# A three-part transformer program on one core: attention taken one head at a time, and two sums of a modulation placed ahead of the roots of a norm

## The edit

Attention takes a whole head as its unit. A head's three blocks of logits (first queries on first keys, second queries on both) share one PSUM bank. The bias comes first, as one product 384 wide and one of 128; then come the two products of queries and keys. The logits of heads 0 and 1 are issued ahead, and those of head h + 2 ahead of the values of head h. VectorE takes both maxima in one reduction over a buffer of four blocks, one of which holds the constant -1e30, and scales with the two reciprocals of one instruction. ScalarE computes both exponentials of a head, then copies the transposed weights of the head before, 384 wide. In the second modulation ScalarE copies the sums of groups 0 and 1 ahead of the first root, that of group 2 between the roots, and the rest behind the second root.

```diff
@@ -69,7 +69,7 @@
 UNIT_STAGES = [("ada1", 12), ("h1T", 4), ("z", 8), ("dt", 3), ("xbc", 32), ("sc", 24), ("gates", 16), ("xsT", 8),
                ("BT", 2), ("dec", 2), ("ssd", 64), ("sc_out", 8), ("yT", 8), ("ssd_out", 8), ("w_o", 4),
                ("ada2", 12), ("h2T", 4), ("router", 3), ("moe", 6 * 38), ("back", 4), ("a0T", 4), ("f", 3), ("hy_in", 10), ("qkT", 4),
-               ("att", 48), ("pool", 4), ("mix", 4), ("attT", 2), ("hy_out", 4), ("f0T", 4), ("r0T", 4),
+               ("att", 24), ("pool", 4), ("mix", 4), ("attT", 2), ("hy_out", 4), ("f0T", 4), ("r0T", 4),
                ("rw_r", 4), ("rw_k", 4), ("rw_v", 4), ("lw", 1), ("la", 1), ("lg", 2), ("w2", 4), ("a2", 4),
                ("g2", 4), ("L", 4), ("PC", 1), ("artT", 8), ("bT", 4), ("kT", 4), ("rk", 117),
                ("yoT", 4), ("rw_o", 4), ("f1T", 4)]
@@ -520,7 +520,8 @@
         fgate = buf(8, 2)[:, 0:3 * D].rearrange("p (h n) -> p h n", n=3 * P)
         att_tok = tok(buf(9)[:, D:2 * D])
         qT, kTm = feat(buf(10)[:, 0:D]), feat(buf(10)[:, D:2 * D])
-        att_l, att_p, att_pT = (buf(11)[:, 512 * i:512 * (i + 1)].rearrange("p (s n) -> p s n", s=2) for i in range(3))
+        att_l = buf(7)[:, D:2 * D].rearrange("p (s t n) -> p s t n", s=2, t=NT)
+        att_p, att_pT = (buf(11)[:, 768 * i:768 * (i + 1)].rearrange("p (s n) -> p s n", s=2) for i in range(2))
         pooledT, catT = feat(buf(12)[:, 0:D]), feat(buf(13))
         bands = b14.rearrange("p (j g t) -> p j g t", j=NT, g=4)
         pool_w = b15[:, 256:768].rearrange("p (g n) -> p g n", g=4)
@@ -1247,37 +1248,42 @@
                 turn("qkT", i, [src[:, t, (2 * (i % 2) + c) * P:(2 * (i % 2) + c + 1) * P]
                                 for c in range(2) for t in range(NT)])
 
-            def logits(n):
-
-                h, t = n // NT, n % NT
+            def logits(h):
+
                 base, pair = HD * (h % 2), h // 2
-                dst = pb("att", 3 * n)
-                claim(pe, "att", 3 * n)
-                q_h = qT[base:base + HD, pair, tokens(t)]
-                k_h = kTm[base:base + HD, pair, 0:P * (t + 1)]
-                mm = pe.matmul(dst[:, 0:P * (t + 1)], q_h, k_h, start=True, stop=False, skip_group_check=True)
-                if t == 0:
-                    mm = pe.matmul(dst[:, 0:P], le, fgate[:, h, 0:P], start=False, stop=True, skip_group_check=True)
-                else:
-                    pe.matmul(dst[:, 0:P], ones, fgate[:, h, 0:P], start=False, stop=False, skip_group_check=True)
-                    mm = pe.matmul(dst[:, 0:2 * P], le, fgate[:, h, P:3 * P], start=False, stop=True,
-                                   skip_group_check=True)
-                filled(mm, "att", 3 * n)
-
+                dst = pb("att", 3 * h)
+                claim(pe, "att", 3 * h)
+                q_h, k_h = qT[base:base + HD, pair, :], kTm[base:base + HD, pair, :]
+                pe.matmul(dst[:, 0:3 * P], le, fgate[:, h, :], start=True, stop=False, skip_group_check=True)
+                pe.matmul(dst[:, P:2 * P], ones, fgate[:, h, 0:P], start=False, stop=False, skip_group_check=True)
+                pe.matmul(dst[:, 0:P], q_h[:, 0:P], k_h[:, 0:P], start=False, stop=False, skip_group_check=True)
+                mm = pe.matmul(dst[:, P:3 * P], q_h[:, P:2 * P], k_h, start=False, stop=True, skip_group_check=True)
+                filled(mm, "att", 3 * h)
+
+            def turn_weights(h):
+                pe.wait_ge(sem("att_p"), 2 * h + 2)
+                turn("att", 3 * h + 1, [att_p[:, h % 2, k * P:(k + 1) * P] for k in range(3)])
+
+            def attended(h):
+                was_read(pe, "att", 3 * h + 1)
+                claim(pe, "att", 3 * h + 2)
+                cols = slice(h * HD, (h + 1) * HD)
+                for n, (t, k) in enumerate(((0, 0), (1, 0), (1, 1))):
+                    mm = pe.matmul(pb("att", 3 * h + 2)[:, t * HD:(t + 1) * HD], att_pT[:, h % 2, n * P:(n + 1) * P],
+                                   v_tok[:, k, cols], start=(k == 0), stop=(k == t), skip_group_check=True)
+                filled(mm, "att", 3 * h + 2)
+
+            pe.wait_ge(sem("fgate"), 24)
             all_read(pe, "qkT", 4)
-            pe.wait_ge(sem("fgate"), 24)
             logits(0)
-            for n in range(2 * FOX_H):
-                h, t = n // NT, n % NT
-                if n + 1 < 2 * FOX_H:
-                    logits(n + 1)
-                pe.wait_ge(sem("att_p"), n + 1)
-                turn("att", 3 * n + 1, [att_p[:, n % 2, k * P:(k + 1) * P] for k in range(t + 1)])
-                was_read(pe, "att", 3 * n + 1)
-                small_product("att", 3 * n + 2, pb("att", 3 * n + 2)[:, 0:HD],
-                              [(att_pT[:, n % 2, k * P:(k + 1) * P], v_tok[:, k, h * HD:(h + 1) * HD])
-                               for k in range(t + 1)])
-            pe.wait_ge(sem("hy_params_in"), 64)
+            logits(1)
+            turn_weights(0)
+            for h in range(FOX_H):
+                if h + 2 < FOX_H:
+                    logits(h + 2)
+                attended(h)
+                if h + 1 < FOX_H:
+                    turn_weights(h + 1)
             pe.wait_ge(sem("hy_params_in"), 64)
             for g in range(4):
                 small_product("pool", g, pb("pool", g)[:, 0:T],
@@ -1285,7 +1291,7 @@
             all_read(pe, "pool", 4)
             for g in range(4):
                 small_product("mix", g, pb("mix", g)[:, 0:T], [(pool_w[:, g, :], pooledT[:, g, :])])
-            pe.wait_ge(sem("att_out"), 16)
+            was_read(pe, "att", 3 * FOX_H - 1)
             turn_all("attT", att_tok, 4)
             pe.wait_ge(sem("lo_catT"), 1)
             all_read(pe, "attT", 2)
@@ -1683,9 +1689,9 @@
                 y_half(STEPS - 1)
                 round_tiles("hy_in", 0, 1)
 
-            def partial_sums(stage):
-
-                for u in range(6):
+            def partial_sums(stage, first=0, end=6):
+
+                for u in range(first, end):
                     full(act, stage, 2 * u)
                     if u >= 2:
                         full(act, stage, 2 * u - 3)
@@ -1780,9 +1786,11 @@
                 else:
                     round_tile("w_o", j - 5, turn=True)
             round_tile("w_o", 3)
+            partial_sums("ada2", 0, 2)
             root(2)
+            partial_sums("ada2", 2, 3)
             root(2)
-            partial_sums("ada2")
+            partial_sums("ada2", 3)
             round_tiles("moe", 0, 1)
             act.wait_ge(sem("h2_ready"), 1)
             act.dma_start(h2_rows.rearrange("(t p) n -> p t n", p=P), h_tok).then_inc(sem("h2_stored"), 16)
@@ -1823,18 +1831,23 @@
                 step.read(fn(hy[i // 2][:, i % 2, :], pb("hy_in", i), ACT.Sigmoid if i // 2 == 3 else ACT.Copy),
                           "hy_in", i)
             copy_units("qkT", 4, lambda i: buf(10)[:, i * 512:(i + 1) * 512])
-            for n in range(2 * FOX_H):
-                t = n % 2
-                act.wait_ge(sem("att_max"), n + 1)
-                if n >= 2:
-                    full(act, "att", 3 * (n - 2) + 1)
-                w = P * (t + 1)
-                step(fn(att_p[:, n % 2, 0:w], att_l[:, n % 2, 0:w], ACT.Exp, bias=sml("rs", 1, n),
-                        accum_out=sml("sq", 1, n)), "att_p")
-                full(act, "att", 3 * n + 1)
-                if n >= 2:
-                    full(act, "att", 3 * (n - 2) + 2)
-                step.read(fn(att_pT[:, n % 2, 0:w], pb("att", 3 * n + 1)[:, 0:w], ACT.Copy), "att", 3 * n + 1)
+            def turned_weights(h):
+                full(act, "att", 3 * h + 1)
+                if h >= 2:
+                    full(act, "att", 3 * (h - 2) + 2)
+                step.read(fn(att_pT[:, h % 2, :], pb("att", 3 * h + 1)[:, 0:3 * P], ACT.Copy), "att", 3 * h + 1)
+
+            for h in range(FOX_H):
+                act.wait_ge(sem("att_max"), h + 1)
+                if h >= 2:
+                    full(act, "att", 3 * (h - 2) + 1)
+                step(fn(att_p[:, h % 2, 0:P], att_l[:, h % 2, 0, P:2 * P], ACT.Exp, bias=sml("rs", 1, 2 * h),
+                        accum_out=sml("sq", 1, 2 * h)), "att_p")
+                step(fn(att_p[:, h % 2, P:3 * P], att_l[:, h % 2, 1, :], ACT.Exp, bias=sml("rs", 1, 2 * h + 1),
+                        accum_out=sml("sq", 1, 2 * h + 1)), "att_p")
+                if h:
+                    turned_weights(h - 1)
+            turned_weights(FOX_H - 1)
             for g in range(4):
                 full(act, "pool", g)
                 step.read(fn(pooledT[:, g, :], pb("pool", g)[:, 0:T], ACT.Copy), "pool", g)
@@ -2452,28 +2465,35 @@
             rest_of_tiles("hy_in", 8, 9)
             rest_of_tiles("hy_out", 0, 1)
 
-            def attend(n):
-
-                h, t = n // NT, n % NT
-                full(dve, "att", 3 * n + 2)
-                step(dve.reciprocal(sml("ms", 1), sml("sq", 1, n)))
+            def row_max(h):
+
+                full(dve, "att", 3 * h)
+                if h >= 2:
```

(40 more changed lines are left out.)

## What the kernel has to compute

```python
def _forgetting_attention(q, k, v, cum):        # q, k, v: b, 8 heads, 256 tokens, 64
    ...
        logits = (jnp.einsum('bhqd,bhkd->bhqk', q_i, k).astype(jnp.float32) * scale
                  + c_i[..., :, None] - cum[..., None, :])
        causal = key_pos[None, :] <= q_pos[:, None]
        p = jax.nn.softmax(jnp.where(causal, logits, -1e30), axis=-1)
        return jnp.einsum('bhqk,bhkd->bhqd', p.astype(v.dtype), v)

def _fox_pool_mixer(...):
    ...
    log_f = jax.nn.log_sigmoid(f_logit.astype(jnp.float32) + f_bias.astype(jnp.float32))
    cum = jnp.cumsum(log_f, axis=1).transpose(0, 2, 1)
    attn = _forgetting_attention(q, k, v, cum).transpose(0, 2, 1, 3).reshape(b, s, FOX_WIDTH)
    attn = attn * jax.nn.sigmoid(og)
    pool = _multiscale_causal_pool(u, pool_w, pool_scale)
    return jnp.concatenate([attn, pool], axis=-1) @ w_out
```

## The kernel as it stood

| what | before |
|---|---|
| median of three runs | 2043.93 us (2041.96 to 2044.03) |
| profiled execution | 2045.49 us, span 2043.6 us |
| TensorE matmul, busy | 1761.6 us (86%) |
| TensorE weight load, busy | 1242.0 us (61%) |
| VectorE, busy | 907.5 us (44%) |
| ScalarE, busy | 624.9 us (31%) |
| GpSimd, busy | 562.8 us (28%) |
| mean granted TensorE clock | 0.917 |

### One profiled run, no edit

One profiled execution on the slowest core, in us unless ns is written; L12 is line 12 of the kernel. 1 busy time (PEld: TensorE's weight loads), 2 busy tenths in 40 slices (PEclk: granted clock), 3 DMA queues, 4 the chain that ended last, 5 costly groups with the idle time before them and its releaser, 6 DMA issues. The chain is left out here.

```text
span 2043.6 us, 29154 instructions
## 1 busy us (share of the span) xinstructions
PE 1761.6 (86%) x12110; PEld 1242.0 (61%) x12110; DVE 907.5 (44%) x1297; ACT 624.9 (31%) x837; POOL 562.8 (28%) x411
## 2 busy tenths in 40 slices
PE   5989998897778898896699489889997979988998
PEld 1789997794533333332233166568886849867887
DVE  3367625765611111110111655355547765576543
ACT  2454345431211111110111044334434433224442
POOL 0168887200335545463554100000000000400000
PEclk9999999998879999897899787589998988988999
DMA  9545551246499999999888722045553510013552
GB/s 395 195 145 186 186 186 63 79 184 241 195 422 414 398 387 370 396 390 375 334 352 310 298 103 103 0 160 187 186 190 142 191 51 24 4 63 124 185 185 103
DMA packets 71272, 434.29 MB, mean 213 GB/s; under 512 B 24112, under 2 KB 24128, under 8 KB 30064
## 3 DMA queue, kind: packets, MB, share of 16 engines
q0 software_dynamic: 43536, 229.57, 28.2%
q1 hardware_dynamic: 27200, 201.34, 26.5%
q10 hardware_dynamic: 416, 1.66, 0.2%
HBM read 562.49 MB, written 22.02 MB: 286 GB/s over the span
## 5 line engine op out<-in xcount | busy, mean ns | idle before, releaser
L814 PE MATMUL ps<-ring_lo,arena_r 128*128 128x512 f32 x888 | 355.6, 400 | 0.0
L1051 PE MATMUL ps<-arena 128*32 128x512 f32 (+2 forms) x832 | 248.8, 625 | 15.1 <-DMA spare<-in_moe_gu,arena 6.4
L1051 PE MATMUL ps<-ring,arena 128*32 128x512 f32 (+2 forms) x560 | 228.2, 640 | 32.5 <-DMA ring<-in_moe_gu,arena 22.3
L813 PE MATMUL ps<-arena_r 128*128 128x512 f32 x528 | 211.5, 401 | 7.0 <-DVE arena_r L2056 7.0
L851 PE MATMUL ps<-arena_r,ring_lo 128*128 128x256 f32 x768 | 215.2, 280 | 0.0
L815 PE MATMUL ps<-arena_r 128*128 128x512 f32 x528 | 207.6, 393 | 0.0
L814 PEld LDWEIGHTS ps<-ring_lo,arena_r 128*128 128x128 f32 x888 | 171.4, 193 | 35.5
L2030 DVE TENSOR_TENSOR ring_lo<-ring,arena_r 128x2048 fp32r<-128x2048 f32 x66 | 150.7, 2291 | 77.6 <-ACT arena_r L1568 77.5
L2392 DVE SCALAR_TENSOR_TENSOR arena<-ps,arena 128x256 f32<-128x256 f32 x38 | 18.4, 484 | 355.4 <-ACT arena L1673 340.7
L1568 ACT ACTIVATE high<-ring 128x2048 fp32r<-128x2048 f32 x62 | 118.5, 1914 | 134.1 <-PE ps L849 68.7
L631 POOL TENSOR_TENSOR ring_lo<-ring,high 128x2048 fp32r<-128x2048 f32 x28 | 128.4, 4588 | 102.9 <-ACT high L1568 102.9
(11 more groups left out here) (448 smaller groups left out, 3534.6 us busy)
## 6 DMA issues: line engine op xcount, KB each, us to landing
ring<-in_weights SPq DMA_DIRECT2D x183, 1024.0 KB, 4.8
arena<-y_all SPq DMA_DIRECT2D x4, 2048.0 KB, 16.6
arena<-in_b_ada POOLq DMA_DIRECT2D x2, 1536.0 KB, 13.1
arena<-in_ln POOLq DMA_DIRECT2D x2, 1024.0 KB, 4.8
arena<-in_lora POOLq DMA_DIRECT2D x1, 1152.0 KB, 5.4
arena<-in_x POOLq DMA_DIRECT2D x1, 1024.0 KB, 12.4
h_rows<-arena ACTq DMA_DIRECT2D x1, 1024.0 KB, 4.9
arena<-in_bands POOLq DMA_DIRECT2D x1, 1024.0 KB, 12.6
```

The lines of the kernel that those rows point to most:

```text
L813: head = pe.matmul(dst, hi, w, start=start, stop=False, skip_group_check=True)
L814: pe.matmul(dst, hi, rest, start=False, stop=False, skip_group_check=True)
L1051: mm = pe.matmul(pb("moe", mu("gu", i))[at, :], x_cols[:, k, at], gu_w[s % SETS][:, k * 512:(k + 1) * 512], start=(k == 0), stop=(k == KC ...
```

## Timing with the edit

Faster: a run takes 1.5% less time than it did.

The changed kernel took 2014.74 us (median of four runs, 2008.11 to 2016.99), the kernel before 2043.98 us beside it. The ratio is 0.9854, with a 95% interval of 0.9829 to 0.9878. The forecast was 2014 us.

The account below looks back on a forecast made before the run. Second modulation and attention were taken to lie on the path that sets the end: 2043.9 - 7 (modulation) - 21 (attention) - 2 (pool's products) = 2014 us, range 2003 to 2028 us.

Parts of the forecast that it names:

- 13 us less for attention at 1.2 GHz throughout: Attention: the saving expected if the clock stayed at 1.2 GHz for the whole stage, 13 us instead of 21 us.
- The second modulation: Second modulation: two partial sums ahead of the first root remove TensorE's 10.56 us wait; VectorE then bounds it; 7 us less.
- the 1.6 us that were forecast: Second modulation: VectorE's norm was to end about 1.6 us later than before, near 500 us.
- the rival that DMA in the experts eats it: Experts: DMA eats the modulation's freed 7 us; part of the slower case, about 2046 us, chance of slower 0.01.
- Attention: Attention: denser stream lets the clock rise for part of the stage, 4.7 us a head, 38 us plus 2; 21 us less.
- The filling of the new pipeline: Attention: 2 us added to the 38 us of heads to fill the new pipeline.
- The pool's products: Pool's products: about 2 us less if they find a higher clock.
- The rival that the handoffs of whole heads still cost 7.6 us: Attention: handoffs keep a head at 7.6 us at 1.2 GHz; part of the slower case, about 2046 us, chance of slower 0.01.

## Looking back

### Why the prediction was right in its sum, and where its terms were off

**The main cause of the gain is attention, and in it fewer waits, cheaper heads and a higher clock together.** Attention fell from 60.7 to 35.2 us in the two profiles, and with the attention alone changed the kernel took 2017.8 us against 2044.0 us. The change has two parts: the whole head as the unit, and the order, with logits two units ahead and the transposed weights copied one unit late. Whole heads in the old order brought attention to 49.7 us, and the new order with the old blocks of 128 queries to 50.5 us, both at a granted clock of 0.50 (1.2 GHz) but for the first products. Together these two would give 39.5 us if their gains only added up; the change gave 35.2, and in it the clock rose to 2.4 GHz 15 us into the stage. That the clock counts by itself is shown twice. Filling the gaps of the old kernel's attention with 32 useless products, with its order and handoffs kept, cut attention from 60.7 to 46.7 us: a head took 7.6 us until the clock rose and 5.2 us behind that. Filling the two gaps at the start of the changed kernel's attention cut it from 35.2 to 30.4 us, and this kernel took 2005.6 us. An estimate from the changed kernel's own rows: a head takes 5.4 us at the low clock and 3.3 us at the high one, and five heads ran at the high one, so at 1.2 GHz throughout attention would take about 35.2 + 5 x 2.1 = 46 us. By that, some 15 of the 25.5 us come from waits and products, less than the 21 us that the two parts save apart, and some 10 from the clock. The forecast had 13 us less for attention at 1.2 GHz throughout.

**The second modulation, forecast at 7 us less, was right.** From its first product to the modulated rows' first transpose it took 26.4 us instead of 33.1, and with this part alone changed the kernel took 2038.0 us against 2044.0 us. The mechanism was in the main the forecast one: the wait of 10.56 us went, and VectorE bounded what was left, its norm ending 17.1 us behind the first product instead of 15.5, the 1.6 us that were forecast. One thing was not in the forecast: VectorE's last addition waited 1.03 us for a sum of rows, ahead of which TensorE had waited 3.4 us for weights from the DMA. Where VectorE's wait was absent, with the partial sums alone changed, the stage took 25.4 us; where it was 2.07 us, with the old blocks in the new order, 27.5 us. Routing and experts kept the lead, so the rival that DMA in the experts eats it fell.

**Attention, forecast at 21 us less, was mis-sized; it measured 25.5 us less.** For a head the forecast took 5.7 us at 1.2 GHz, 3.8 us at 2.4 GHz and a mean of 4.7 us. Measured were 5.4 and 3.3 us, with the high clock from about 1262 to 1278 us. The mechanism, waits away first and then a clock that rises for part of the stage, was right. The filling of the new pipeline, forecast at 2 us, was taken rather too small: with the clock held at 2.4 GHz from the first logits on, attention took 30.4 us, 4 us more than eight heads of 3.3 us.

**The pool's products, forecast at 2 us less by a higher clock, gained nothing.** From the last values to the output product it took 13.98 us before and 14.15 us after, both at a mean clock of 0.84. The forecast took the clock of attention to last. But the last two heads have no logits left to hide the copies behind (TensorE waits 2.40 and 0.63 us for them), and the clock fell to a mean of 0.63 in the seven microseconds around the end of attention. That these waits brought it down is likely, but no run shows it by itself. Where the clock did last, in the old kernel with its gaps filled, this stretch took 11.7 us at a mean clock of 1.00, so the 2 us were sized rightly and only their condition failed. The stretch before, in the changed kernel, and with the filled gaps:

```profile
1314.36:1328.34 13.98, 9.25 (x37) 7.54 (x37) 3.32 (x7) 7.26 (x12) 0.00 (x0) 0.84 0.00 0
...
1282.16:1296.31 14.15, 9.41 (x39) 7.77 (x39) 3.45 (x7) 7.26 (x12) 0.00 (x0) 0.84 0.00 0
...
1293.58:1305.32 11.74, 7.01 (x36) 5.80 (x37) 3.32 (x7) 7.26 (x12) 0.00 (x0) 1.00 0.00 1
```

**The sum of 2014 us met 2014.7 us partly by offsetting misses.** Attention gave 4.5 us more than forecast, the pool 2 us less. The parts that the change leaves alone took 3.6 us more in the profile of the changed kernel: 3.7 more up to the modulation, 3.7 less from there to attention, 3.6 more behind the output product's start. These parts also differ among the other profiles: the modulation starts between 483.0 and 487.8 us, and routing, experts and the way to attention take between 730.7 and 737.5 us. The part behind the output product's start took 718.9 us in the changed kernel, the most of all profiles, and 715.7 us with the attention alone changed, so the new attention does not explain it. Why these parts differ stays open.

**The rival that the handoffs of whole heads still cost 7.6 us fell**: even with whole heads in the old order, at 1.2 GHz, a head takes 6.4 us.

The Trainium skill ("TensorE: Matmul & The Clock Gate", Part 1 on the clock gate) says that the array is at 1.2 GHz by default and that activity releases it. The filled gaps agree: with more products in the same order the clock went from 0.50 to 1.00. The Trainium skill ties the gate, in the same part, to how busy the engine has been. Here the profile's busy share alone does not tell the clock: with the old blocks in the new order TensorE counted as busy for 25 of 25 us at 0.50.

### What to carry to other kernels

Where a stage of small f32 products sits at a granted clock of 0.50, count its time twice: once for the waits and once for the clock, and look in the windows for what the engine did before the clock rose or fell. Two changes that each take waits out of such a stage may be worth more together than apart (11 and 10 us alone, 25.5 together), so a small gain from one is no reason to drop the other. Products that nobody reads, placed in TensorE's idle gaps, are a quick test of how much of a stage is the clock, and at the entry of this stage even a gain: 4.8 us of attention, with the kernel at 2005.6 us against 2014.7 us, measured at different times.

### What the runs showed of the hardware that was not expected

- A granted clock of 0.50 held for a whole stage in which the profile counts TensorE as busy all the time: with the old blocks in the new order, 25.00 of 25.00 us. The changed kernel's first heads count as 8.00 of 8.00 us busy too, and there the clock rose. Both do the same multiplications for a head, in 6.24 us and in 5.4 us. So the busy time of the profile did not tell here whether the clock would rise; what does decide it stays open.
- The clock fell without a long wait. The changed kernel entered attention at 1.00, waited 1.72 us for a copy, ran its logits at 1.00 for 2 us, and fell to 0.50 at about 1249 us. With that gap and the next one filled it held at 1.00 through the 27.66 us from the first logits on.
- Once risen, the clock held at 1.00 with waits of 0.7 us in every second head: 6.47 of 8.00 us busy in the changed kernel from 1270 to 1278 us. It held too at 14.01 of 16.00 us busy with the old order's gaps filled:

```profile
1280.00:1296.00 16.00, 14.01 (x81) 10.86 (x80) 8.54 (x36) 5.16 (x17) 0.00 (x0) 1.00 0.00 2
```
- 32 extra products made a stage 14 us shorter (60.7 to 46.7 us).
